# TensorE's expert tiles: a branch-free loop and eight written-out tiles in place of one loop with a branch

**Trace summary.** The page is one execution under the profiler, slowest core; times in us unless marked ns, Lnnn a source line. Parts: engine busy times, 40 slices in busy tenths (PEclk is TensorE's granted clock), DMA queues, the critical chain, the costliest instruction groups (busy, mean ns, idle before and its releaser), DMA issues.

```text
span 978.1 us, 16666 instructions
## 1 busy us (share of the span) xinstructions
PE 949.3 (97%) x5934; PEld 839.1 (86%) x5934; DVE 674.1 (69%) x872; ACT 532.3 (54%) x608; POOL 277.4 (28%) x187
## 2 busy tenths in 40 slices
PE   7999999999999999999999999889999999999986
PEld 6998899889889988999999978778878888888864
DVE  6497789679768967411111123689999999999956
ACT  7647364544826554222222233558788787887843
POOL 2314334222413321433444350113131121211171
PEclk9999999999999999999999999999999999999988
DMA  9653052232314220433333487489999999999996
GB/s 263 239 169 105 24 151 65 70 107 59 97 40 131 64 87 22 119 87 86 86 86 86 123 255 307 173 277 332 410 415 413 414 414 413 415 413 413 409 217 169
DMA packets 146792, 201.07 MB, mean 206 GB/s; under 512 B 13640, under 2 KB 89822, under 8 KB 146628
## 3 DMA queue, kind: packets, MB, share of 16 engines
q1 hardware_dynamic: 138538, 173.17, 51.1%
q0 software_dynamic: 4656, 16.21, 5.6%
q10 hardware_dynamic: 3562, 11.23, 2.9%
HBM read 176.62 MB, written 23.97 MB: 205 GB/s over the span
## 4 chain that ended last, share of the span: by engine, by line
PE 84%; DVE 8%; DMA 3%; issue 2%; ACT 2%; SPq 0%; DVEq 0%; ACTq 0%
PE PJ L518 70%; DVE MEM_R L2242 3%; PE NM L1525 2%; PE MS L1498 2%; DMA t_rows<-MEM 1%; PE PJ L1455 1%; PE MS L1733 1%; DMA CHUNK<-in_w_up_dram 1%; DMA RAW_VG<-in_w_in_dram 1%; PE MS L1518 1%; PE NM L518 1%; PE PJ L1377 1%; DVE MEM_R L2368 1%; PE NM L1771 1%; PE PJ L1552 1%
## 5 line engine op out<-in xcount | busy, mean ns | idle before, releaser
L518 PE MATMUL PJ<-MEM_R 128*128 128x272 f32 (+2 forms) x4800 | 773.8, 321 | 7.1 <-issue 3.6
L518 PEld LDWEIGHTS PJ<-MEM_R 128*128 128x128 f32 x4800 | 692.0, 189 | 69.1 <-issue 7.9
L778 POOL TENSOR_TENSOR MEM_R<-RAW,MEM_R 128x1024 fp32r<-128x1024 f32 x74 | 182.3, 2471 | 335.3 <-ACT MEM_R L931 315.7
L2242 DVE TENSOR_TENSOR MEM_R<-CHUNK,MEM_R 128x2048 fp32r<-128x2048 f32 x100 | 226.4, 2292 | 15.8 <-ACT MEM_R L1226 15.6
L1226 ACT CAST MEM_R<-CHUNK 128x2048 fp32r<-128x2048 f32 x100 | 190.6, 1914 | 46.0 <-DMA CHUNK<-in_w_gate_dram 24.5
L931 ACT CAST MEM_R<-RAW 128x1024 fp32r<-128x1024 f32 x78 | 81.4, 1048 | 130.9 <-DMA RAW<-in_w_in_dram 38.3
L2140 DVE TENSOR_TENSOR MERGED<-PJ,MEM 128x544 f32<-128x544 f32 x14 | 10.1, 724 | 122.0 <-PE PJ L518 122.0
L863 POOL COPY MEM<-MEM 128x1 uint32 (+1 forms) x16 | 7.0, 437 | 219.3 <-PE MS L1733 219.3
L1965 DVE SCALAR_TENSOR_TENSOR MEM<-MEM 128x548 f32<-128x548 f32 x72 | 56.9, 790 | 9.1 <-DVE MEM L1965 1.9
L858 POOL DMA_INDIRECT MEM<-t_rows,MEM x18 | 39.2, 2179 | 25.7 <-POOL MEM L863 12.9
L1011 ACT COPY MEM<-PJ 128x272 f32<-128x272 f32 x24 | 9.1, 377 | 33.0 <-PE PJ L518 33.0
(11 more groups left out here) (356 smaller groups left out, 923.9 us busy)
## 6 DMA issues: line engine op xcount, KB each, us to landing
CHUNK<-in_w_gate_dram SPq DMA_DIRECT2D x34, 1024.0 KB, 12.8
CHUNK<-in_w_up_dram SPq DMA_DIRECT2D x34, 1024.0 KB, 12.0
CHUNK<-in_w_down_dram SPq DMA_DIRECT2D x34, 1024.0 KB, 11.6
RAW<-in_w_in_dram SPq DMA_DIRECT2D x54, 512.0 KB, 3.7
expert_rows<-MEM ACTq DMA_DIRECT2D x15, 512.0 KB, 6.2
expert_rows<-MEM SPq DMA_DIRECT2D x10, 512.0 KB
kept_rows<-MEM SPq DMA_DIRECT2D x4, 1024.0 KB
RAW<-in_w_pa_dram SPq DMA_DIRECT2D x8, 512.0 KB, 3.6
```

What stands on the lines that cost most here:

```text
L518: ins = pe.matmul(out, w(a), x(b), start=first and n == 0, stop=last and n == 2)
L778: tt(lo, raw[slot], hi.bitcast(F32), ALU.subtract).then_inc(lo_done, 1)
L2242: tt(moe_hl[c][1], moe_raw[c], moe_hl[c][0].bitcast(F32), ALU.subtract).then_inc(chunk_lo[c], 1)
```

**Timings so far.**

| | us |
|---|---|
| median of three runs | 977.4 |
| profiled execution | 979.91 |
| its span in the trace | 978.1 |
| TensorE busy in the span | 949.3 (97%) |
| share of TensorE in the chain that ended last | 84% |
| a stage of the expert loop, from turn to turn (911.17 to 928.98) | 17.8 |

**Reference program.**

```python
for e in range(N_EXPERTS):
    hid = jax.nn.silu(t @ w_gate[e]) * (t @ w_up[e])
    out = out + combine[:, e:e + 1] * (hid @ w_down[e])
```

**Modification.** On TensorE alone, tiles 2 to 14, which exist whatever the routing, run in a loop without a branch. Tiles 15 to 22 are written out, each under a branch of its own against the register `last`. The written-out tiles have constants where the loop computes semaphore values from its counter. Nothing is changed on the other engines.

```diff
             last = pe.value_load(last_i[0:1, 0:1], min_val=NE - 1, max_val=TILES - 1)
-            with pe.Fori(2, TILES) as i:
-                with pe.If(i < last):
-                    gate_up(i)
-                    turn_rows(i + 2)
-                    down(i)
-                    turn_hidden(i)
+
+            def stage(i):
+
+                gate_up(i)
+                turn_rows(i + 2)
+                down(i)
+                turn_hidden(i)
+
+            with pe.Fori(2, NE - 1) as i:
+                stage(i)
+            for i in range(NE - 1, TILES - 1):
+                with pe.If(last > i):
+                    stage(i)
             gate_up(last)
             down(last, (4,))
             turn_hidden(last)
```

**Estimate beforehand.** TensorE's path was taken to bound the kernel: four fetches of 8.8 us, with the jumps about 10 us, are 6.4 us more than the present 3.62 us stop, with the same clock loss. Forecast 983.5 us, range 974.5 to 990.

**Effect.** The kernel now needs 0.7% more time.

The change makes the kernel slower: 984.09 us (median of seven runs, 983.22 to 987.1) against 977.59 us for the kernel before (median of seven, 974.32 to 980.47). The ratio is 1.007 with a 95% interval of 1.0055 to 1.0085, that is 5.4 to 8.3 us more. The forecast was 983.5 us.

The account below looks back on a forecast made before the run.

Parts of the forecast that it names:

- TensorE's path sets the end: Expert stage: TensorE has no wait left, one stage follows the other at 17.8 us, so its losses there move the end.
- a body is about 0.7 block and the seven nearly five: Passed code after the last full stage: 168 instructions a stage, some 245 a block, so nearly five blocks never run.
- four fetches stand open, at 2.2 us each, one block being fetched ahead: Jumps after the last full stage: four block fetches one behind the other, 8.8 us, latency taken from 32 KB loads.
- the jumps themselves take some 1.2 us: The seven forward jumps after the last full stage: added to 8.8 us of fetches, they make about 10 us.
- the clock loss stays: Behind the stop: granted clock 0.50 and then 0.75, 60 matmuls in 16.73 us, the same loss after the change.
- The other side: Code already on chip, jumps under 1.5 us, clock up; gathers let at most 2.7 us arrive: 974.8 us; faster 0.29.

**Why the prediction was right.**

**The main cause.** The change lost its time in one stop of TensorE, 9.86 us instead of 3.62 us, between the last full expert stage and the last tile. The stop comes from seven jumps, each over one written-out stage that is never run; the code of these stages is nearly five blocks of 16 KB, and five further blocks came on the instruction queue, one behind the other. With the same seven jumps and the unused stages taken out the stop was 0 us and the kernel took 976.1 us against 976.98 us before, which is no difference clear of noise (ratio 0.998 to 1.0008). With the same code behind a single jump the stop was 0.58 us and the time 976.15 us. So neither the number of jumps nor the presence of the code makes the loss, but the two together. That the jumps wait for code that isn't on chip yet is the reading that fits; the profile shows the blocks and the stop, not what a jump waits for.

**That TensorE's path sets the end.** Right for the kernel as changed. The stop grew by 6.24 us and the last add of the sums began 5.0 us later; the 60 matmuls behind the stop gave 0.56 us back, and the stage in front happened to end 0.69 us earlier. The medians differ by 6.5 us (5.4 to 8.3 us by the interval of the ratio).

**That a body is about 0.7 block and the seven nearly five.** Right. With the same seven jumps, code for seven stages brought five blocks more than none (27 against 22), and for three stages two more (24).

**That four fetches stand open, at 2.2 us each, one block being fetched ahead.** The total came out, 10 us forecast with the jumps and 9.86 us measured, but not by these factors, and that is partly luck. In the changed kernel three further blocks, not four, began before TensorE went on at 938.58 us: at 927.0, 930.0 and 935.5 us (the kernel with the unused code taken out has none of these). The first began 1.7 us before the stop, while TensorE was still multiplying, so part of the fetching was hidden: 11.6 us from it to the going on, less 1.7 us, is the stop of 9.9 us. Shared out evenly the 11.6 us are 3.9 us a block, but that is no price of a fetch. With code for three stages two further blocks began at 928.0 and 931.5 us and TensorE went on at 932.19 us, 4.2 us behind the first, some 2.1 us a block. With one jump over the same code three blocks began at 927.0, 930.0 and 936.0 us, nearly as in the changed kernel, and TensorE had gone on at 929.71 us. What one fetch costs a jump that waits for it, why the blocks inside the stop lie 5.5 us apart, and how far ahead blocks are fetched stay open.

The Trainium skill, page "Runtime: NRT & Kernel Launch", section "Instruction fetch mechanics", says that instructions come in 16 KiB blocks, fetched ahead in sequence, and that a taken branch to a target outside the current window waits for its block. The blocks of 16 KB and the stop that grows with the code under the seven jumps, from 0 to 2.38 to 9.86 us, agree with it; behind a single jump over all seven stages, which lands nearly five blocks further on, only 0.58 us of stop showed, so such a wait was small or hidden there. The same section gives this as a reason to unroll; here the unrolled stages were the code that was jumped over, and the loop's empty rounds, with a stop of 3.62 us, were cheaper.

**That the jumps themselves take some 1.2 us.** Too high as a part of the stop: with nearly nothing under them the seven left no visible stop. (The change removes eight empty rounds, as the prediction's own reading of the stop has it, and not seven.)

**That the clock loss stays.** Right. Behind the stop the granted clock was 0.50, the lower of TensorE's two levels, as before the change, and 60 matmuls took 16.17 us, near the 16.73 us of before; without a stop they took 13.96 us at 1.00.

**The other side: that even a vanished stop would save at most 2.7 us.** Its mechanism was right: in the profiled execution with seven jumps and no unused code, which had no stop and no clock loss behind the last full stage, the row gathers set the end, the last landing at 964.2 us and TensorE waiting 3.2 us for it. The forecast of 974.8 us for this case was too hopeful. Measured were 976.1 us with the unused code left out, 976.15 us with one jump and 976.59 us with the branch-free loop alone, none of them different from the 976.98 us of the kernel before beyond noise. The bound held for these medians, though it was read a little wrong: in the kernel before the gathers' queue moved packets until 964.7 us and not 963.3 us, and what waits for the last gather is TensorE's last four matmuls, which began at 967.59 us, so at most 2.9 us were to be had there. Single executions scatter by more than that (975.24 to 979.09 us in the kernel before), and in the profiled execution with the branch-free loop alone, with a stop of 2.65 us, TensorE's chain still ended last. So the stop of 3.62 us stands in the chain that ended last, but a second chain, that of the gathers, is almost as long.

**What to carry to other kernels.**

Code whose branch skips it is not free: where seven jumps stepped through it piece by piece, the engine stood still for 9.86 us. Put a single branch around all of the rare code, or leave it in a loop: while the loop over the expert tiles ran, from 700 to 940 us, the kernel before brought no block of instructions. What the single branch costs when some of the rare stages do run was not measured, since these inputs skip all seven. And before shortening a stop on the path that ends last, look when the next chain would end: here a TensorE without the stop gained nothing that could be measured, 2 us at the most by the interval.

**What the hardware showed that was not expected.**

- Three instruction blocks at nearly the same times, 927, 930 and 936 us, went with a stop of 9.86 us in one kernel and of 0.58 us in another. The blocks on the queue don't tell the stop; how the jumps pass over them does.
- Seven jumps over a few instructions each are invisible, 0 us of idle time, while seven rounds of a loop left 2.65 us.
- The clock loss behind a stop did not grow with it beyond a few microseconds. 60 matmuls took 14.05 us after 0.58 us of idle time, 15.56 us after 2.38 us, 16.73 us after 3.62 us and 16.17 us after 9.86 us.
- The length of a wait alone doesn't tell the clock behind it. At the end of the kernel with one jump TensorE waited 2.54 us for the last gather, the granted clock fell to 0.50 and its last four matmuls took 3.68 us; with seven jumps and no unused code it waited 3.17 us, the granted clock stayed at 1.00 and they took 1.98 us. Each is a single execution.
